# Product-key layers with six key places and an earlier first weighing; the first attention's first modulation row in thirds

**Trace summary.** How to read it: one execution, slowest core, us unless ns; L and a number is a source line. 1 busy time by engine, 2 the same in 40 slices (tenths; PEclk the granted TensorE clock), 3 DMA queues, 4 the chain that set the end, 5 groups by cost and what they waited for, 6 DMA issues and landing times. The chain is left out here.

```text
span 2268.4 us, 20493 instructions
## 1 busy us (share of the span) xinstructions
PE 1849.5 (82%) x6526; PEld 1002.0 (44%) x6526; DVE 1312.5 (58%) x3199; ACT 616.4 (27%) x1407; POOL 746.5 (33%) x708
## 2 busy tenths in 40 slices
PE   6897899969876998877868788998698886877777
PEld 4556332329665544333323336666454432333333
DVE  4465300027367767667676645555677667677664
ACT  3353111115622222212222224543221222212221
POOL 1000144410103543543444420230443344543442
PEclk9998899989988999998989897999899898988999
DMA  8853999979439999999999976553999999999996
GB/s 301 321 215 116 365 400 399 401 279 273 185 106 384 412 409 414 421 421 422 421 421 417 422 331 241 186 216 96 398 413 409 415 422 421 421 421 421 421 419 284
DMA packets 212014, 786.05 MB, mean 347 GB/s; under 512 B 29399, under 2 KB 89559, under 8 KB 146116
## 3 DMA queue, kind: packets, MB, share of 16 engines
q0 software_dynamic: 85408, 547.20, 58.6%
q1 hardware_dynamic: 126500, 237.56, 29.0%
HBM read 806.57 MB, written 13.99 MB: 362 GB/s over the span
## 5 line engine op out<-in xcount | busy, mean ns | idle before, releaser
L1968 PE MATMUL psum<-peer_rows,peer_diag 128*128 128x512 f32 x2048 | 962.9, 630 | 236.6 <-ACT peer_diag L2050 236.6
L2112 POOL DMA_INDIRECT peer_rows<-in_peer_uv,peer_expert x512 | 585.5, 1143 | 842.8 <-PE psum L1968 667.0
L2221 DVE CUSTOM_DVE_ANT_0 peer_rows<-peer_rows,peer_norm_h 128x1024 f32<-128x1024 f32 x512 | 617.8, 1223 | 381.7 <-DMA peer_rows<-in_peer_uv,peer_expert 381.6
L1968 PEld LDWEIGHTS psum<-peer_rows,peer_diag 128*128 128x128 f32 x2048 | 408.6, 203 | 773.6 <-issue 495.5
L2050 ACT ACTIVATE peer_diag<-ident,peer_weight 128x128 f32<-128x128 f32 x512 | 164.8, 390 | 618.9 <-DVE peer_weight L2231 588.3
L1261 PE MATMUL psum<-moe_ring,moe_W 128*64 128x512 f32 x640 | 145.4, 600 | 17.0 <-DMA moe_ring<-in_moe_w,moe_piece_i 13.3
L2043 ACT ACTIVATE peer_dots<-peer_dots 128x4 f32<-128x4 f32 (+1 forms) x140 | 28.6, 204 | 286.0 <-DVE peer_dots L2221 285.6
L1261 PEld LDWEIGHTS psum<-moe_ring,moe_W 128*64 128x64 f32 x640 | 46.7, 138 | 112.1 <-issue 111.9
L1509 DVE TENSOR_TENSOR moe_small<-psum,moe_small 128x256 f32<-128x256 f32 x20 | 8.5, 424 | 147.3 <-ACT moe_small L1325 147.3
L1947 PE MATMUL psum<-peer_norm_hT,peer_q_raw 128*128 128x256 f32 x352 | 82.6, 390 | 0.0
L330 PE MATMUL psum<-fox_w_h,fox_hTh 128*128 128x512 f32 (+1 forms) x176 | 72.2, 410 | 7.1 <-DVE fox_w_l L319 5.5
(11 more groups left out here) (461 smaller groups left out, 2367.7 us busy)
## 6 DMA issues: line engine op xcount, KB each, us to landing
moe_ring<-in_moe_w SPq DMA_DIRECT2D x192, 512.0 KB, 12.0
mix_mod_w<-in_mod_w SPq DMA_DIRECT2D x28, 768.0 KB, 8.0
fox_w_raw<-in_fox_in SPq DMA_DIRECT2D x32, 512.0 KB, 5.0
peer_q_raw<-in_peer_q SPq DMA_DIRECT2D x26, 512.0 KB, 23.8
mix_w_raw<-in_w_in SPq DMA_DIRECT2D x24, 512.0 KB, 8.5
lru_in_raw<-in_lru_in SPq DMA_DIRECT2D x22, 512.0 KB, 7.3
fox_mod_w<-in_mod_w SPq DMA_DIRECT2D x12, 768.0 KB, 7.4
peer_rows<-in_peer_uv,peer_expert POOLq DMA_INDIRECT x512, 18.7
```

What stands on the lines that cost most here:

```text
L1968: ins = pe.matmul(Y(t, c), diag[:, j % 2, k, :], R[:, place_of(m), D + c * BANK:D + (c + 1) * BANK], start=m % PICKS == 0, stop=m % PICKS ...
L2112: pool.indirect_dma_start(R[:, place_of(m), :], None, uv, bass.IndirectOffsetOnAxis(ap=expert[:, t, at:at + 1], axis=0))\
L2221: dve.tensor_tensor_reduce(here, here, norm.h[:, t, :], 1.0, 0.0, ALU.mult, ALU.add, dots[:, t, at:at + 1]).then_inc(dotted, 1)
```

**Old kernel.**

- runs before, median (lowest to highest): 2280.85 us (2273.49 to 2281.02)
- the profiled execution's own time: 2270.22 us
- its span: 2268.4 us
- granted TensorE clock, mean: 0.914
- PE busy: 1849.5 us (82%)
- DVE busy: 1312.5 us (58%)
- POOL busy: 746.5 us (33%)
- ACT busy: 616.4 us (27%)
- DMA moved: 786.05 MB, mean 347 GB/s

**Computes.**

```python
def ada_modulation(c, w, b):
    mod = jax.nn.silu(c) @ w + b
    shift, scale, gate = jnp.split(mod, 3, axis=-1)
    return shift[:, None, :], scale[:, None, :], gate[:, None, :]
...
def first_block(x, ...):
        h = rms_norm(x, norm1_g[layer])
        proj = h @ w_in[layer]
        ...
        y_d = diff_attention(q_d, k_d, v_d, ..., bias_diff, lambda_init)
        y_m = moba_attention(q_m, k_m, v_m, ..., bias_moba)
        x = x + jnp.concatenate([y_d, y_m], axis=-1) @ w_out[layer]
        x = x + hier_moe(rms_norm(x, norm2_g[layer]), ...)
...
def peer_ffn(h, q_w, subkey1, subkey2, expert_u, expert_v):
        q = (xc @ q_w).reshape(TOKEN_CHUNK, PEER_HEADS, 2, PEER_HALF)
        s1 = jnp.einsum('thd,hnd->thn', q[:, :, 0], subkey1)
        s2 = jnp.einsum('thd,hnd->thn', q[:, :, 1], subkey2)
        v1, i1 = lax.top_k(s1, PEER_TOPK)
        v2, i2 = lax.top_k(s2, PEER_TOPK)
        cand = v1[..., :, None] + v2[..., None, :]   # 16 x 16 candidates
        top_s, top_c = lax.top_k(cand, PEER_TOPK)
        expert = e1 * PEER_KEYS + e2
        g = jax.nn.softmax(top_s, axis=-1)
        act = gelu(jnp.einsum('thkd,td->thk', expert_u[expert], xc))
        return jnp.einsum('thk,thkd->td', g * act, expert_v[expert])
```

**Modification.** Row 0 of the first attention's modulation is now computed in three column thirds, each of eight weight pieces of 512 KB, four products of 256 columns per piece. They no longer run between the first twelve input pieces: two run after the first turn and 22 in map steps 0 to 5. Row 2 keeps its 16 pieces, but its four own places are those that the thirds use, so all 16 are loaded after them. The bias curve is copied and stored earlier. In the product-key stages the key tables have six places in place of four, and tables 2 to 5 are loaded ahead of query blocks 4 and 5; the first weighing (four rows) comes right after the first four dots, ahead of the second selection, which itself moves ahead of the second batch's dots; on ScalarE the first gelu and the first diagonals come before the third head's scores are taken.

```diff
-    def dve(self, dve, weights=None):
+    def dve(self, dve, weights=None, meanwhile=None):
         chain = Chain(dve, self.chain_sem)
 
         chain.step(dve.tensor_tensor_reduce(self.h[:, 1, :], self.core.x[:, 1, :], self.core.x[:, 1, :], 1.0, 0.0, ALU.mult, ALU.add,
                                             self.stat[:, 0, 1:2]))
         used = self.n_rows * KD
+        if meanwhile is not None:
+            meanwhile()
         dve.wait_ge(self.rows_turned, 1)
         chain.step(dve.tensor_copy(self.cols[:, 0:used], self.core.psum[:, 7, 0:used]))
         gain, shift, scale = (self.cols[:, j * KD:(j + 1) * KD] for j in range(3))
...
-        mod_b = core.sbuf(ctx, "mix1_mod_b", [P, 2, 2, BANK])
-        mods = ModProduct(core, "mix1_mod", (0, 2), core.sbuf(ctx, "mix1_mod_w", [P, 4, MODW // 2]),
-                          [mod_b[:, n] for n in range(2)], core.sbuf(ctx, "mix1_mod_c", [P, KD]), ((6, 7), m.late),
-                          lent=core.lent, lent_from=16, lent_free=(m.stream.used, m.n_in))
+        mod_b = core.sbuf(ctx, "mix1_mod_b", [P, 2, BANK])
+        mod_w = core.sbuf(ctx, "mix1_mod_w", [P, 4, MODW // 2])
+        mods = ModProduct(core, "mix1_mod", (2,), mod_w, [mod_b[:, :, :]], core.sbuf(ctx, "mix1_mod_c", [P, KD]), (m.late,),
+                          lent=core.lent, lent_from=0, lent_free=(m.stream.used, m.n_in))
+        first_row = RowByThirds(core, "mix1_row", 0, mods, mod_w[:, :, :], core.sbuf(ctx, "mix1_row_b", [P, 3, BANK // 2]),
+                                (m.free[0], m.late[0], m.free[0]), m.taken[0])
+        in_space_of = lambda slot: -(-(slot + 1) * mods.HALF // first_row.THIRD)
         with nc.Block() as block:
+            in_step = (2, 5, 8, 11, 16, 19, 24)
+
...
-                for q in range(12):
-                    m.load(sp, 8 + q, 9 + q)
-                    mods.load(sp, q)
-                    if q == 4:
-                        mods.load_bias(sp)
-                for q in range(12, 16 + mods.slots):
-                    mods.load(sp, q)
-                m.load(sp, 20, 31)
-                for q in range(16 + mods.slots, mods.total):
+                m.load(sp, 8, 11)
+                for q in range(first_row.slots):
+                    m.load(sp, 11 + q, 12 + q)
+                    first_row.load(sp, q)
+                m.load(sp, 17, 20)
+                first_row.load_bias(sp)
+                for i in range(6):
+                    for q in range(first_row.slots + in_step[i] - in_step[0], first_row.slots + in_step[i + 1] - in_step[0]):
+                        if q < first_row.TOTAL:
+                            first_row.load(sp, q)
+                    m.load(sp, 20 + 2 * i, min(22 + 2 * i, 31))
+                mods.load_bias(sp)
+                for q in range(mods.total):
+                    if mods.held_by[q] < 0 and mods.place_of[q] < mods.slots:
+                        sp.wait_ge(first_row.w_used, first_row.TOTAL - first_row.slots + in_space_of(mods.place_of[q]))
                     mods.load(sp, q)
                 m.load(sp, 31, 32)
+                first_row.store(sp)
                 mods.store(sp, 0)
-                mods.store(sp, 1)
+                first_row.all_stored(sp)
                 mods.all_stored(sp)
...
                 mods.clear(pool)
-                pool.wait_ge(mods.b_clear, 2)
-                norm.pool(pool)
-
-
+                first_row.clear(pool)
+                pool.wait_ge(mods.b_clear, 1)
+                pool.wait_ge(first_row.b_clear, 1)
                 pool.wait_ge(curve_copied, 1)
                 pool.dma_start(d["curve"], curve[:, :]).then_inc(curve_stored, 16)
-                m.scale_gains(pool)
+                norm.pool(pool)
+
+
                 pool.wait_ge(curve_stored, 16)
                 to = d["skewed"].tensor
                 pool.dma_start(bass.AP(to, 0, [[P * BANK, N_REL_HEADS], [BANK + 1, P], [1, REACH]]), spread(d["curve"][:, 0:REACH], 1, P))\
                     .then_inc(curve_stored, 16)
+                m.scale_gains(pool)
                 pool.wait_ge(curve_stored, 32)
                 pool.dma_start(bias[:, :, :], bass.AP(to, P - 1, [[BANK, P], [P * BANK, N_REL_HEADS], [1, SEQ]])).then_inc(bias_landed, 16)
...
                 for n in range(12):
                     m.piece(pe, n)
-                    if n >= 2:
-                        mods.pe(pe, n - 2)
-                for q in range(10, 12):
-                    mods.pe(pe, q)
                 pe.wait_ge(curve_copied, 1)
                 m.turn(pe, 0)
-                for q in range(12, 16):
-                    mods.pe(pe, q)
+                for q in range(in_step[0]):
+                    first_row.pe(pe, q)
                 for i in range(MAPS + 2):
-                    if i == 1:
-                        pe.wait_ge(mods.b_added, 2)
                     m.step(pe, i)
                     if i < 6:
+                        if i in (2, 4):
+                            pe.wait_ge(first_row.added, i // 2)
                         m.piece(pe, 12 + 2 * i)
+                        if i % 2:
+                            for q in range(in_step[i], in_step[i] + 3):
+                                first_row.pe(pe, q)
                         m.piece(pe, 13 + 2 * i)
+                        for q in range(in_step[i] + 3 * (i % 2), in_step[i + 1]):
+                            first_row.pe(pe, q)
                     if i == 6:
                         for t in range(NT):
                             pe.wait_ge(m.taken[t], m.last + 1)
-                        for q in range(16, 20):
+                        for q in range(4):
                             mods.pe(pe, q)
+                        pe.wait_ge(first_row.added, 3)
                         m.turn(pe, 1, (0,))
                     if i == 7:
                         m.turn(pe, 1, (1,))
                     if 7 <= i < 13:
-                        mods.pe(pe, 20 + 2 * (i - 7))
-                        mods.pe(pe, 21 + 2 * (i - 7))
+                        mods.pe(pe, 4 + 2 * (i - 7))
+                        mods.pe(pe, 5 + 2 * (i - 7))
                     if i == 13:
                         m.turn_y(pe, 0, m.y_ready, (1, 2))
                     if i >= 14 and i < 16:
                         m.piece(pe, m.n_in + i - 14)
-                pe.wait_ge(mods.b_added, 4)
+                pe.wait_ge(mods.b_added, 2)
...
             @block.vector
             def _(dve):
-                norm.dve(dve, weights=lambda: m.subtract_to(dve, 1))
+                def take_curve():
+                    dve.wait_ge(curve_done, 1)
+                    dve.tensor_copy(curve[:, :], core.psum[0:N_REL_HEADS, 4, :]).then_inc(curve_copied, 1)
+
+                norm.dve(dve, weights=lambda: m.subtract_to(dve, 1), meanwhile=take_curve)
                 m.subtract_to(dve, 2)
-                dve.wait_ge(curve_done, 1)
-                dve.tensor_copy(curve[:, :], core.psum[0:N_REL_HEADS, 4, :]).then_inc(curve_copied, 1)
                 chain = Chain(dve, chain_sem)
                 m.subtract_to(dve, 4)
...
                         m.variance(dve, 1)
                     if i < 5:
                         m.subtract_to(dve, 16 + 2 * i)
+                    if i in (1, 3, 5):
+                        first_row.add_bias(dve, i // 2)
                     if i == 5:
                         m.scale(dve, chain, 1)
...
@@ -1075,6 +1096,68 @@
 
     def all_stored(self, sp):
         sp.wait_ge(self.stored, 32 * len(self.which))
+
+
+class RowByThirds:
+
+
+    THIRD = MODW // 3
+    WIDE = THIRD // 4
+    TOTAL = 3 * KD
+
+    def __init__(self, core, name, m, mods, w, b, banks, emptied):
+        self.core, self.m, self.mods, self.b = core, m, mods, b
+        self.places = w.rearrange("p n c -> p (n c)").rearrange("p (n c) -> p n c", c=self.THIRD)
+        self.slots = self.places.shape[1]
+        self.regions, self.emptied = [core.psum[:, n, 0:self.WIDE] for n in banks], emptied
+        s = lambda n: core.sem(name + "_" + n)
+        self.w_used, self.b_clear, self.b_landed, self.added, self.stored = (s(n) for n in ("w_used", "b_clear", "b_landed", "added", "stored"))
+        self.w_landed = [s(f"w_landed{k}") for k in range(self.slots)]
+
+    def chunk(self, row, n):
+        return row[n * self.THIRD:(n + 1) * self.THIRD].rearrange("(g c) -> g c", c=self.WIDE)
+
+    def clear(self, eng):
+        eng.memset(self.b[:, :, :], 0.0).then_inc(self.b_clear, 1)
+
+    def load_bias(self, sp):
+        sp.wait_ge(self.b_clear, 1)
+        for n in range(3):
+            sp.dma_start(self.b[0:P:ModProduct.COLS, n, :], self.chunk(self.core.dram["mod_b"][self.m], n)).then_inc(self.b_landed, 16)
+
+    def load(self, sp, q):
+        wait_past(sp, self.w_used, q - self.slots + 1)
+        n, k = q // KD, q % KD
+        sp.dma_start(self.places[:, q % self.slots, :], self.core.dram["mod_w"][self.m][k * P:(k + 1) * P, n * self.THIRD:(n + 1) * self.THIRD])\
+          .then_inc(self.w_landed[q % self.slots], 16)
```

(59 more changed lines are left out.)

**After the run.** Run time went down by 1.1%.

The changed kernel took 2257.65 us (median of four runs, 2254.81 to 2259.75) against 2280.84 us for the kernel before (median of four runs, 2273.49 to 2281.02): the ratio is 0.9894, with a 95% interval of 0.9872 to 0.9917, so it is faster by about 1%, 23 us by the medians. The two profiled executions lie closer together: spans of 2253.0 and 2268.4 us, 15.4 us apart. The 8 us between these two differences are a part of the question.

The account below looks back on a forecast made before the run. TensorE's order was taken to pace the first attention, gathers to bound the product-key stages. Terms 29 - 13 - 5 + 2.5, about 14 us gained, gave 2267 us, between 2257 and 2278.

Parts of the forecast that it names:

- the mechanism in the first attention: Input stretch: without row 0's pieces and weight waits on TensorE, first scores come near 61 us, 29 us earlier.
- the term of the product-key stages: Both product-key stages, bound by gathers: only dips in the transfer rate show, 1.5 us in one window, together 2.5 us gained.
- Main cause, the first attention: First attention as a whole: 29 us gained, 13 and 5 us given back, so it keeps about 11 us.
- What the thirds cost in the steps: Map steps of the first attention: 22 thirds on a busy TensorE, say 0.6 us each, give 13 us back.
- What row 2 gives back: First attention: four lost preloaded pieces add 7.7 us of transfers behind the input pieces; about 3 hide, 5 us come back.
- one dip to 349 GB/s: One window of a product-key stage: the rate falls to 349 GB/s from 413, a loss of 1.5 us.
- the 18.7 us wait for the third head's key table: Product-key stage: the wait delays the first weighted sum and freeing of places, but transfers fill nearly all of it.

**Why the time fell by more than predicted.**

The predicted time was 2267 us with a range of 2257 to 2278; measured were 2257.65 us, at the range's lower edge (the ratio 0.9894 on the base of 2280.85 us that the prediction used gives 2256.7, just below it), and the gain was 23 us where 14 were forecast. The direction holds, and so does the mechanism in the first attention; the term of the product-key stages was read from one execution that lacked what other executions lose there.

- **Main cause, the first attention: 14.5 us in this pair of traces, predicted 11.** Row 0's sixteen weight pieces were used ahead of the first scores, ten between the input pieces and six behind them. There they cost TensorE their products (an estimate: sixteen times 0.89 us, 14 us), the waits for their weights (11.8 us in all, 6.46 at once) and a stretch at the lower clock behind the longest wait (granted clock 0.76 from 50 to 60 us). With row 0 left out of the kernel before, the first scores came at 59.5 us in place of 90.3; with the change they come at 61.6. The prediction said 61 and a gain of 29 us; 29.2 were measured. The products come back in the steps, the waits for the weights do not. The size differs between executions: the stage took 206.2 to 211.2 us in four traces with the old first attention, 189.4 and 192.7 us in two with the new one.
- **What the thirds cost in the steps: 11.2 us, predicted 13.** A third took 0.48 us, not 0.6. A whole piece has three products of 512 columns and took 0.89 us (four in 3.55 us, in step 6 of the kernel before); a third has four of 256 columns on four groups of 32 outputs. The Trainium skill's page "TensorE: Matmul & The Clock Gate", section "Why this matters for your kernels", says that products of few outputs run side by side when each lands in its own group of columns. The rows agree: with two thirds of the columns, a third took 0.54 of the time, near the half that its products are in length (256 columns to 512).
- **What row 2 gives back: 3.8 us in step 6, of which 0.8 was regained later; predicted 5.** The prediction put this on transfers of 7.7 us behind the input pieces. The idle time in front of its first piece, 1.94 us, ended with VectorE's copy of the last input chunk and not with a load; the four pieces then took 5.3 us in place of 3.6, with the granted clock at 0.83 in that window. So the size was near and the reason another.
- **The product-key stages: predicted 2.5 us; this step failed.** The step read the loss from one dip to 349 GB/s in the one trace at hand, and took the 18.7 us wait for the third head's key table as covered by transfers. In that trace it nearly was: in this pair of traces the two stages together are no shorter than before (2.2 us longer). But the wait is not the same in every execution. In the five traces with the old order of loads, six of ten product-key stages waited 17.7 to 19.1 us for that table and were 695.7 to 700.7 us long; four waited 27.3 to 32.6 us and were 702.7, 707.6, 710.1 and 712.9 us long, 6 to 13 us more than the same stage of the trace that was read. In all ten GpSimd issued fifteen gathers, one for each place, and then stood still until the first weighted sum, 17.9 to 21.5 us in the six and 28.8 to 34.3 us in the four. In the four the transfers already issued ran out in that time (in the longest wait 146, 206 and 370 GB/s in three windows of 10 us after 409, worth 12.3 us); this idle time of the DMA engines is called the gap below.
- **What the loads ahead changed.** With the key tables loaded ahead, in three traces, the third head's table was there in time in six of six stages, and from 30 to 130 us after a stage's start every window of 10 us moved 406 to 414 GB/s. This held even where a load was slow again: in one of these stages the issue of two tables took 21.42 us and TensorE waited 6.64 us for the fourth head's, and the stage was 697.2 us long. The two changes of order on VectorE and ScalarE were not needed for it: key places and loads alone took 2270.9 us beside 2281.1 us, a ratio of 0.9969 (0.9948 to 0.9990), so 2 to 12 us less. Against a stage without the gap there is no gain: the second such stage was 700.9 to 703.0 us long with the tables ahead and 699.7 to 700.7 us without them where the wait was short.
- **Where the sign was there to be seen.** The profiled execution of the kernel before had taken 2270.22 us, 10.6 us less than the median of the runs. The prediction subtracted terms read from the former from a base that was the latter. Of the 23 us between the two medians the pair of traces shows 14.5 us in the first attention. The remaining 8 us have the size of the gap, and three of the four runs of the kernel before lie near 2281 us, as its runs with the gap would; but this is argued from the group of the run times, since those runs left no trace. It is not the only reading: the kernel before had medians of 2280.84, 2270.11 and 2281.14 us on three occasions, and the first attention's half alone, measured beside 2270.11 us, took 2258.73 us, 1.1 us above the whole change. The half and the whole were not measured side by side.

What stays open is why the issue of four tables takes 9.4 us in one execution and 27.3 us in another; no run varied that by itself. The Trainium skill's page "DMA: Bandwidth & Descriptors", section "Queues, rings and completion order", says that a DMA engine takes turns between queues, a packet at a time; no run here shows the packets' turns.

**What to carry to other kernels.**

Before a term is read from a trace, compare the traced execution's own time with the median of the runs: where they differ by more than the term, the trace may lack what the median pays for, and a short wait that is covered in it may be uncovered in other executions. A small table that a chain needs early is best loaded ahead of the bulk that would stand in its way; the gain is not the wait but the idle time of whatever runs out of room behind it. And side products belong where the engine that runs them has no other transfer to wait for: moved from a stretch that was short of transfers into one that was not, the same row cost 11 to 14 us (189.4 and 192.7 less 178.6, the next stage's start with it and, in one trace, without it) in place of 28 to 33 (206.2 to 211.2 less 178.6).

**What the runs showed of the hardware.**

In one product-key stage of the kernel before, SyncE's issue of four loads of 64 KB lasted from 687 to 714 us (27.26 us, one of the four alone 18.37 us), and the table that TensorE waited for came at 731 us; the DMA engines moved 406 to 419 GB/s from 696 to 726 us. In another execution of the same program the issue of the same four loads lasted 9.40 us. Four products of 256 columns on 32 outputs each took 0.48 us together. In the kernel without row 0 a wait of 1.33 us on TensorE, at 68.8 us, was followed by products at the lower level (0.43 us apart in place of 0.23 until 72.5 us, and a granted clock of 0.77 from 66 to 72 us); with the wait itself that is what put step 2 there 3.1 us later.
